# First x tile of a gated hybrid block loaded through ScalarE's DMA queue instead of SyncE's

## The chip, the cores and the metric

The kernel runs on the 8 cores of one Trainium2 chip, one launch, and every core computes its own 128 of the 1024 output rows. The metric is the device time of one execution in microseconds, that of the slowest core. Nothing is exchanged between the cores: each one loads all the data it needs from its own memory copies.

## The reference, cut to what matters

One residual block over x (1024 frames of 1024 channels), float32. A combined input projection feeds a forgetting attention of 16 heads and a gated linear recurrence; both are gated, projected, merged and projected again.

```python
h = rms_norm(x, pre_norm_w)
z = h @ w_in + b_in                      # q k v f gate_a x_r gate_r mg_a mg_r
y_a = forgetting_attention(q, k, v, log_sigmoid(f)) * silu(gate_a) @ w_branch_a
y_r = rg_lru(causal_depthwise_conv(x_r), r, i, lam) * silu(gate_r) @ w_branch_r
m = sigmoid(mg_a) * y_a + sigmoid(mg_r) * y_r
x = x + rms_norm(m @ w_out, post_norm_w)
```

## The kernel before, in words

Each core keeps the whole turned x (channels on partitions, 1024 frames along the row) as eight tiles of 128x1024, `kt` 0 to 7. A product of float32 operands is made of three passes: every operand is split into a high part (`h_hi`, `w_hi`) and the rest (`h_lo`, `w_lo`), and TensorE multiplies hi by hi, hi by lo and lo by hi. The high parts are written by ScalarE (a Copy with a scale or without), the low parts by VectorE (a subtraction). Weights come in slabs of 128x1024 through a ring of seven.

The engines' programs are written out by hand, and semaphores join them. The start of the kernel is what the change touches:

- SyncE (`load_half`, lines 317 to 319, and the calls below it, lines 321 to 329) issues, in this order: the first half of weight slab 0 (line 319, 256 KB), the first half of x tile 0 (line 322, 256 KB, semaphore `s_xt0`), its second half (line 323, 256 KB, semaphore `s_xt[0]`), the first half of slab 1 (256 KB), x tile 1 whole (line 326, 512 KB), the second halves of slabs 0 and 1, then x tiles 2 to 7 and the ring of the slabs (line 315).
- ScalarE issues one DMA, `small` (line 636, 88 KB: the per-channel tables, the pre-norm weights among them). Then it loads a table and takes one square root (line 638), and goes on in a fixed order: `first_hi(0, 0)` (line 506: the high part of slab 0's first half), `h_high_first()` (line 520: the high part of the first half of x tile 0, scaled by the pre-norm weights, so it waits for `small` and for `s_xt0`), `h_high(0)` (line 515: the second half of tile 0, waits for `s_xt[0]`), `first_hi(1, 0)` (line 506: slab 1), `x_squared(0)` (line 510), `h_high(1)` and so on, two instructions for each further tile.
- VectorE makes `w_lo` of these halves (line 865) and `h_lo` (line 878), which waits for the squares of the same tile.
- TensorE starts with `tile_part` (line 1301) for slab 0 (`xr`, into `ps_a`) and slab 1 (`k`, into `ps_b`). For each `kt` it issues passes 0 and 1 of `ps_a`, passes 0 and 1 of `ps_b`, then pass 2 of both: 12 matmuls of 128x512. The first needs only the first half of `h_hi` of tile 0, the second needs the second half.
- GpSimd waits for `small` too (line 386) and makes tables of the convolution from it.

After this start, TensorE goes through all projections, attention and recurrence; all that follows is triggered by semaphores, not by time.

Of the kernel before, what the change touches and what calls it, by code (L numbers as in the profile page):

```python
# [26 lines left out]
BANK = 512  # L27
# [84 lines left out]
def width(n):  # L112

    if FIRST["v", 0] <= n <= LAST["v", 0]:
        return min(V0_TILES, KT - (n - FIRST["v", 0]) * V0_TILES) * V0_COLS
    return D


def build(nc, xt, x, pad_mask, small_d, b_merge, post_w, gate_w, slabs, out):
# [8 lines left out]
    with ctx:  # L128
# [3 lines left out]
        def both(name, shape):  # L132

            at = nc.sbuf_base
            return sb(name, shape, f32r), nc.alloc_sbuf_tensor_at(name + "_f32", shape, f32, offset=at)

        def sem(name):
            return ctx.enter_context(nc.semaphore(name))

        h_hi = sb("h_hi", [P, KT, SEQ], f32r)  # L140
        h_lo, h_lo_f = both("h_lo", [P, KT, SEQ])
# [78 lines left out]
        s_xt = [sem(f"x_turned_in_{t}") for t in range(KT)]  # L220
        s_xt0 = sem("x_turned_in_0_first_half")
# [34 lines left out]
        def finished(engine, job):  # L256

            engine.wait_ge(s_used, LAST[job] + 1)
# [49 lines left out]
        with nc.Block() as block:  # L308

            @block.sync  # L310
            def _(sy):
                def load(n):
                    if n >= RING_LO:
                        sy.wait_ge(s_used, n - RING_LO + 1)
                    sy.dma_start(w_lo_f[:, n % RING_LO, 0:width(n)], slabs[n][:, 0:width(n)]).then_inc(w_in_sem[n % RING_LO], 16)

                def load_half(n, b, done):
                    cols = slice(b * BANK, (b + 1) * BANK)
                    sy.dma_start(w_lo_f[:, n, cols], slabs[n][:, cols]).then_inc(done, 16)

                load_half(0, 0, s_first_in[0])
                sy.dma_start(h_lo_f[:, 0, 0:BANK], xt[0][:, 0:BANK]).then_inc(s_xt0, 16)
                sy.dma_start(h_lo_f[:, 0, BANK:], xt[0][:, BANK:]).then_inc(s_xt[0], 16)
                load_half(1, 0, s_first_in[1])
                for kt in range(1, KT):
                    sy.dma_start(h_lo_f[:, kt, :], xt[kt]).then_inc(s_xt[kt], 16)
                    if kt == 1:
                        for n in range(2):
                            load_half(n, 1, w_in_sem[n])
                for n in range(2, RING):  # L330
                    load(n)
                    if n in W_OUT_AFTER:
                        g = W_OUT_AFTER.index(n)
                        if g < 2:
                            sy.wait_ge(s_k_half, 1)
                        else:
                            finished(sy, ("k", CT - 1))
                        two = slice(2 * g, 2 * g + 2)
                        sy.dma_start(wo_raw[:, two, :], slabs[FIRST["wo", 0] + 2 * g:FIRST["wo", 0] + 2 * g + 2].rearrange("k p c -> p k c")).then_inc(s_wo_in[g], 16)

                sy.wait_ge(s_ur, CT)
                sy.dma_start(x_own, x).then_inc(s_fin_in, 16)
                sy.dma_start(post_b, post_w.to_broadcast([P, D])).then_inc(s_fin_in, 16)
                for b in range(2):
                    sy.wait_ge(s_oadd, b + 1)
                    sy.dma_start(out[:, b * BANK:(b + 1) * BANK], y_out[:, b * BANK:(b + 1) * BANK]).then_inc(s_stored, 16)
                sy.wait_ge(s_stored, 32)
# [100 lines left out]
            def _(act):  # L448
# [182 lines left out]
                def w_out_hi(g):  # L631
                    two = slice(2 * g, 2 * g + 2)
                    act.wait_ge(s_wo_in[g], 16)
                    nc.scalar.activation(wo_hi[:, two, :], wo_raw[:, two, :], ACT.Copy).then_inc(s_wohi, 1)

                act.dma_start(small[:, :], small_d).then_inc(s_prm, 16)
                act.wait_ge(s_one, 1)
                nc.scalar.activation(st8[:, 2, TT:TT + 1], st8[:, 0, TT:TT + 1], ACT.Sqrt).then_inc(s_ostd, 1)

# [1038 lines left out]
```

## Time and profile before

| what | us |
| --- | --- |
| median of 3 runs | 473.52 |
| lowest and highest of them | 472.08, 475.14 |
| the profiled execution, its own time | 469.97 |
| its span on the slowest core (core 7), first to last instruction | 468.1 |
| spans of the eight cores | 461.7 to 468.1 |

The profiled execution's time is 1.9 us longer than the span of its slowest core, and 3.6 us shorter than the median of the three timed runs. All times in the rows below count from the first instruction of the core that is named.

### The profile page before, as it was taken

To read this page: it belongs to the slowest core of one execution; us is meant where nothing else is said; L and a number is where in the kernel's file an instruction comes from. 1 tells how busy PE (TensorE), PEld (TensorE's weight loads), DVE (VectorE), ACT (ScalarE), POOL (GpSimd) and SP (SyncE) were. 2 spreads that over 40 slices of the span, in tenths; PEclk is the share of its full clock that TensorE was granted. 3 is DMA by queue.
4 is the path that set the end of the run, shared out by engine and by line. 5 is a ranking of instruction groups with operands and counts; after the bars stand their busy time and mean duration, and the time that the engine had idled before them with its cause. 6 is when DMAs were issued, how large, how long until landed. Compare 5 with 4: busy or idle time off the path is not lost. (4 is left out here: it accounts for less than half of the span.)

```text
span 468.1 us, 5776 instructions; the slowest of 8 cores (461.7 to 468.1 us)
## 1 busy us (share of the span) xinstructions
PE 448.0 (96%) x2154; PEld 364.8 (78%) x2154; DVE 347.6 (74%) x406; ACT 299.6 (64%) x368; POOL 40.9 (9%) x101
## 2 busy tenths in 40 slices
PE   1999999999999999999999999999999999998995
PEld 0889988788888878887888888887888888874563
DVE  3892797888699767968679665967679665883795
ACT  4971497854966895549846684629664865584821
POOL 3114010111000010001000100001000100000000
PEclk9989999999999999999999989999999989999998
DMA  7942066455112851149301551159110640397721
GB/s 210 315 128 90 1 168 204 144 144 132 46 46 62 251 146 45 48 116 298 85 15 35 138 141 42 48 169 274 57 47 6 207 110 0 120 261 251 275 85 45
DMA packets 17771, 58.59 MB, mean 125 GB/s; under 512 B 2672, under 2 KB 2800, under 8 KB 17744
## 3 DMA queue, kind: packets, MB, share of 16 engines
q1 hardware_dynamic: 14912, 51.98, 36.1%
q0 software_dynamic: 2688, 6.16, 5.1%
q8 instruction: 17, 0.28, 0.2%
q10 hardware_dynamic: 144, 0.09, 0.2%
q14 instruction: 10, 0.08, 0.1%
HBM read 53.37 MB, written 0.72 MB: 116 GB/s over the span
## 5 line engine op out<-in xcount | busy, mean ns | idle before, releaser
L818 DVE TENSOR_TENSOR w_lo<-w_lo_f,w_hi 128x1024 fp32r<-128x1024 f32 (+2 forms) x68 | 80.5, 1204 | 18.8 <-ACT w_hi L462 18.7
L462 ACT ACTIVATE w_hi<-w_lo_f 128x1024 fp32r<-128x1024 f32 (+2 forms) x68 | 69.5, 1042 | 11.8 <-DMA w_lo_f<-in_slabs 6.2
L1301 PE MATMUL ps_b<-h_hi,w_hi 128*128 128x512 f32 x224 | 72.6, 406 | 0.0
L1301 PE MATMUL ps_b<-h_hi,w_lo 128*128 128x512 f32 x224 | 71.1, 399 | 0.0
L1301 PE MATMUL ps_b<-h_lo,w_hi 128*128 128x512 f32 x224 | 70.7, 398 | 0.0
L1301 PE MATMUL ps_a<-h_hi,w_hi 128*128 128x512 f32 x128 | 41.4, 406 | 9.9 <-ACT h_hi L520 9.9
L1301 PEld LDWEIGHTS ps_b<-h_hi,w_lo 128*128 128x128 f32 x224 | 43.4, 194 | 9.3
L1301 PEld LDWEIGHTS ps_b<-h_lo,w_hi 128*128 128x128 f32 x224 | 43.3, 193 | 9.4
L1301 PEld LDWEIGHTS ps_b<-h_hi,w_hi 128*128 128x128 f32 x224 | 41.7, 194 | 7.9 <-DVE w_lo L865 0.4
L1301 PE MATMUL ps_a<-h_lo,w_hi 128*128 128x512 f32 x128 | 40.7, 400 | 0.0
L1301 PE MATMUL ps_a<-h_hi,w_lo 128*128 128x512 f32 x128 | 40.6, 399 | 0.0
L1301 PEld LDWEIGHTS ps_a<-h_hi,w_hi 128*128 128x128 f32 x128 | 24.3, 195 | 14.7 <-issue 9.8
L1315 PE MATMUL ps_a<-w_hi,h_hi 128*128 128x512 f32 x80 | 31.5, 393 | 0.8 <-DVE w_lo L818 0.8
L917 DVE SCALAR_TENSOR_TENSOR xc<-xpad,small,xc 128x1024 f32<-128x1024 f32 x24 | 30.8, 1285 | 0.8
L1316 PE MATMUL ps_a<-w_lo,h_hi 128*128 128x512 f32 x80 | 31.3, 392 | 0.0
L1317 PE MATMUL ps_a<-w_hi,h_lo 128*128 128x512 f32 x80 | 31.3, 391 | 0.0
L1301 PEld LDWEIGHTS ps_a<-h_lo,w_hi 128*128 128x128 f32 x128 | 24.7, 194 | 5.4 <-issue 0.3
L1301 PEld LDWEIGHTS ps_a<-h_hi,w_lo 128*128 128x128 f32 x128 | 24.8, 194 | 5.2
L607 ACT ACTIVATE p_t<-ps_x 128x512 fp32r<-128x512 f32 x32 | 17.4, 596 | 15.8 <-PE ps_x L1382 15.5
L955 DVE SCALAR_TENSOR_TENSOR xc_lo_f<-xc_hi_f,xc_lo_f 128x1024 f32<-128x1024 f32 x8 | 9.8, 1224 | 23.3 <-ACT xc_hi_f L591 23.3
L599 ACT ACTIVATE probs<-ps_s,ngm 128x1024 f32<-128x1024 f32 x16 | 17.9, 1117 | 13.1 <-DVE ngm L980 13.1
L939 DVE SCALAR_TENSOR_TENSOR k_lo<-i_t,small,k_hi 64x1024 fp32r<-64x1024 f32 x16 | 20.5, 1280 | 7.7 <-ACT k_hi L541 7.4
(233 smaller groups left out, 873.5 us busy)
## 6 DMA issues: line engine op xcount, KB each, us to landing
w_lo_f<-in_slabs SPq DMA_DIRECT2D x76, 512.0 KB, 5.9
k_hi<-k_hi POOLq DMA_DIRECT2D x16, 256.0 KB, 7.3
h_lo_f<-in_slabs SPq DMA_DIRECT2D x4, 1024.0 KB, 9.9
h_lo_f<-in_xt SPq DMA_DIRECT2D x7, 512.0 KB, 11.3
w_lo_f<-in_slabs SPq DMA_DIRECT2D x4, 256.0 KB, 8.3
merge<-in_b_merge POOLq DMA_DIRECT2D x2, 512.0 KB, 6.4
w_lo_f<-in_slabs SPq DMA_DIRECT2D x2, 408.0 KB, 15.1
h_lo_f<-in_xt SPq DMA_DIRECT2D x2, 256.0 KB, 7.8
```

Of the source, the lines that this page charges most:

```text
L462: nc.scalar.activation(w_hi[:, s % RING_HI, 0:width(m)], w_lo_f[:, m % RING_LO, 0:width(m)], ACT.Copy).then_inc(s_whi, 1)
L599: nc.scalar.activation(probs[:, :], ps_s[:, :], ACT.Exp, bias=ngm[:, u:u + 1], accum_out=rs[:, u:u + 1]).then_inc(s_exp, 1)
L607: nc.scalar.activation(p_t[:, 4 * g:4 * g + 4, 0, :], four(turned_bank(g)), ACT.Copy).then_inc(s_phi, 1)
L818: nc.vector.tensor_tensor(w_lo[:, m % RING_LO, 0:width(m)], w_lo_f[:, m % RING_LO, 0:width(m)], w_hi[:, s % RING_HI, 0:width(m)].bitcast(f ...
L917: nc.vector.scalar_tensor_tensor(xc[:, :], xpad[:, j:j + SEQ], par(f"tap{j}", i), xc[:, :], ALU.mult, ALU.add).then_inc(s_conv, 1)
L939: nc.vector.scalar_tensor_tensor(k_lo[rows, h, :], kk[rows, :], par("k", i, rows), k_hi[rows, h, :].bitcast(f32), ALU.add, ALU.subtract).t ...
L955: nc.vector.scalar_tensor_tensor(s_t, a_t, 1.0, s_t, ALU.add, ALU.mult).then_inc(s_rg, 1)
L1301: last = mm(dst[:, b * BANK:(b + 1) * BANK], w[:, cols], h[:, kt, b * BANK:(b + 1) * BANK], start=(kt == 0 and p == 0), stop=(kt == KT - 1 ...
L1315: mm(dst, h_hi[:, kt, OWN], whi[:, cols], start=(kt == 0), stop=False)
L1316: mm(dst, h_hi[:, kt, OWN], wlo[:, cols], start=False, stop=False)
L1317: last = mm(dst, h_lo[:, kt, OWN], whi[:, cols], start=False, stop=(kt == KT - 1))
```

## The change

The two DMAs of x tile 0 leave SyncE's program and enter ScalarE's, one ahead of the load of `small` and one behind it. Sizes, targets and semaphores stay as they are.

```diff
                 load_half(0, 0, s_first_in[0])
-                sy.dma_start(h_lo_f[:, 0, 0:BANK], xt[0][:, 0:BANK]).then_inc(s_xt0, 16)
-                sy.dma_start(h_lo_f[:, 0, BANK:], xt[0][:, BANK:]).then_inc(s_xt[0], 16)
                 load_half(1, 0, s_first_in[1])
                 for kt in range(1, KT):
                     sy.dma_start(h_lo_f[:, kt, :], xt[kt]).then_inc(s_xt[kt], 16)
@@ scalar engine
+                act.dma_start(h_lo_f[:, 0, 0:BANK], xt[0][:, 0:BANK]).then_inc(s_xt0, 16)
                 act.dma_start(small[:, :], small_d).then_inc(s_prm, 16)
+                act.dma_start(h_lo_f[:, 0, BANK:], xt[0][:, BANK:]).then_inc(s_xt[0], 16)
                 act.wait_ge(s_one, 1)
                 nc.scalar.activation(st8[:, 2, TT:TT + 1], st8[:, 0, TT:TT + 1], ACT.Sqrt).then_inc(s_ostd, 1)
```

## Rows read from the trace of the kernel before

**Rows 1.** The page of core 7, its first line.

```profile
span 468.1 us, 5776 instructions; the slowest of 8 cores (461.7 to 468.1 us)
```

**Rows 2.** Waits of PE on core 7: us in total, times, longest.

```profile
PE ps_a L1301 <- ACT h_hi L520: 9.9, 1, 9.9
PE ps_s L1370 <- DMA k_hi<-k_hi: 1.5, 1, 1.5
...
PE ps_b L1592 <- DVE h_lo L1031: 0.2, 1, 0.2
```

**Rows 3.** Timeline of core 7, start: start us, us, engine, line, idle before.

```profile
0.73 0.41 ACTq L636 DMA_DIRECT2D small<-in_small  x1
...
0.74 0.37 SPq L319 DMA_DIRECT2D w_lo_f<-in_slabs  x1
...
1.17 0.42 SPq L322 DMA_DIRECT2D h_lo_f<-in_xt  x1
...
1.63 0.42 SPq L323 DMA_DIRECT2D h_lo_f<-in_xt  x1
...
2.10 0.43 SPq L319 DMA_DIRECT2D w_lo_f<-in_slabs  x1
...
6.65 0.63 ACT L506 ACTIVATE w_hi<-w_lo_f 128x512 fp32r<-128x512 f32 x1 [3.98 <-DMA w_lo_f<-in_slabs]
...
7.99 0.20 POOL L386 TENSOR_TENSOR sp<-small 128x8 f32<-128x8 f32 x1 [5.75 <-DMA small<-in_small]
...
8.99 0.72 ACT L520 ACTIVATE h_hi<-h_lo_f,small 128x512 fp32r<-128x512 f32 x1 [1.71 <-DMA h_lo_f<-in_xt]
...
9.62 0.72 ACT L515 ACTIVATE h_hi<-h_lo_f,small 128x512 fp32r<-128x512 f32 x1
...
9.85 1.33 PE L1301 MATMUL ps_a<-h_hi,w_hi 128*128 128x512 f32 x2 [9.85 <-ACT h_hi L520]
...
15.16 0.62 PE L1301 MATMUL ps_a<-h_hi,w_hi 128*128 128x512 f32 x2
```

**Rows 4.** Windows of core 7, 2 to 10 us; last columns PEclk, DMA share, GB/s.

```profile
2.00:3.00 1.00, 0.00 (x0) 0.00 (x0) 0.72 (x2) 0.66 (x2) 0.24 (x1) 1.00 0.51 102
3.00:5.00 2.00, 0.00 (x0) 0.00 (x0) 1.27 (x2) 0.00 (x0) 0.00 (x0) 1.00 0.95 93
5.00:7.00 2.00, 0.00 (x0) 0.00 (x0) 0.00 (x0) 0.35 (x1) 0.00 (x0) 1.00 0.70 159
7.00:8.00 1.00, 0.00 (x0) 0.00 (x0) 0.69 (x1) 0.28 (x1) 0.01 (x1) 1.00 0.98 352
8.00:9.00 1.00, 0.00 (x0) 0.00 (x0) 0.01 (x1) 0.01 (x1) 0.77 (x4) 1.00 1.04 414
9.00:10.00 1.00, 0.15 (x1) 0.18 (x1) 0.00 (x0) 1.00 (x2) 0.69 (x5) 1.00 1.01 395
```

**Rows 5.** Timeline of core 6, first landings of slab 0 and small.

```profile
3.86 0.63 ACT L506 ACTIVATE w_hi<-w_lo_f 128x512 fp32r<-128x512 f32 x1 [1.19 <-DMA w_lo_f<-in_slabs]
4.13 0.20 POOL L386 TENSOR_TENSOR sp<-small 128x8 f32<-128x8 f32 x1 [1.89 <-DMA small<-in_small]
```

**Rows 6.** Spans and clocks of the cores, core 6.

```profile
core 6: 464.6 us, clock 0.980
```

**Rows 7.** Timeline of core 6, matmuls of the first x tile and the next.

```profile
7.05 1.35 PE L1301 MATMUL ps_a<-h_hi,w_hi 128*128 128x512 f32 x2 [7.05 <-ACT h_hi L520]
...
12.65 0.62 PE L1301 MATMUL ps_a<-h_hi,w_hi 128*128 128x512 f32 x2
```

**Rows 8.** Timeline of core 1, the same matmuls, with an idle gap.

```profile
7.08 1.39 PE L1301 MATMUL ps_a<-h_hi,w_hi 128*128 128x512 f32 x2 [7.08 <-ACT h_hi L520]
...
10.14 1.22 PE L1301 MATMUL ps_b<-h_hi,w_hi 128*128 128x512 f32 x2 [0.81 <-DVE w_lo L865]
...
13.72 1.05 PE L1301 MATMUL ps_a<-h_hi,w_hi 128*128 128x512 f32 x2
14.57 0.78 PE L1301 MATMUL ps_a<-h_hi,w_lo 128*128 128x512 f32 x2
```

## The prediction

> **What bounds the kernel now.** I read the page first, then the waits of TensorE, then the timeline of the first 16 us and the windows over the same stretch. The span of the slowest core is 468.1 us [rows 1]. The waits of TensorE on it are short: 9.9 us at the very start for the first high part of x tile 0, then 1.5 us for a copy of keys, and the rest of the list goes down to 0.2 us [rows 2]. The reader is to see that after its first matmul TensorE is hardly ever held up: a start that moves by d moves the end by about d, up or down. The other cores bear that out: core 6 (same die, clock 0.980) begins the second x tile at 12.65 and ends after 464.6 us, core 7 begins it at 15.16 and ends after 468.1; 2.5 us later there, 3.5 us later at the end [rows 1, 3, 6, 7].
>
> What sets the start is a chain on the slowest core [rows 3]. SyncE issues the half of slab 0 at 0.74 us, x tile 0 at 1.17 and 1.63, slab 1 at 2.10, each issue some 0.42 us. ScalarE has slab 0 at 6.65, GpSimd has the small table at 7.99, ScalarE starts on the first half of x tile 0 at 8.99, on the second at 9.62, and TensorE starts at 9.85. So 7.8 us lie between the issue of tile 0's first half and its use, against 0.42 for an issue. The windows say why: the DMA engines move 102 GB/s at a share of 0.51 from 2 to 3 us, then 93 at 0.95 and 159 at 0.70, and only from 7 us on 352 to 414 at about 1.0 [rows 4]. From 3 us on the transfers wait for the DMA engines and not for SyncE.
>
> **The change part by part.** Nothing is removed or added in bytes. Two issues of 0.42 us go from SyncE to ScalarE.
>
> SyncE's issues. Slab 1's half goes out at about 1.17 instead of 2.10 and all behind it is 0.93 us earlier too. This is worth something only where the DMA engines had no work; they had some spare in the microsecond 2 to 3 (0.51) and little after.
>
> ScalarE's issues. The first half of x tile 0 goes out at 0.73 instead of 1.17, `small` at about 1.15 instead of 0.73, the second half at about 1.57 instead of 1.63. The table load and the square root come 0.85 us later. ScalarE then waits 3.98 us idle for slab 0 [rows 3], so this costs nothing; on core 6 that idle is 1.19 us and still covers 0.85 [rows 5]. VectorE isn't touched; GpSimd's tables start with `small`, and nobody needs them in these microseconds.
>
> The order of the bytes. This is what can cost. Two queues now share the 16 DMA engines with the same kind of packets. How they share is seen on `small` before: it is 88 KB and issued at the same moment as the 256 KB of slab 0, yet it is in use at 4.13 on core 6 where slab 0 is at 3.86, and at 7.99 on core 7 where slab 0 is at 6.65 [rows 3, 5]. Both have one piece for each of 128 partitions. So the queues take equal turns by pieces and not by bytes: a transfer of 128 pieces on one queue is done together with one of 128 pieces on the other, whatever their sizes. (The Trainium skill, page "DMA: Bandwidth & Descriptors", section "Queues, rings and completion order", says that each DMA engine goes round its rows packet by packet. Those rows agree. With one long queue first in, first out instead, the bytes ahead of tile 0 would not grow at all, and the sum would be the issue time alone.)
>
> I take the bytes that core 7 has moved from its windows [rows 4]: 0.10 MB at 3 us, 0.29 at 5, 0.61 at 7, 0.96 at 8, 1.37 at 9, 1.77 at 10.
> - Before, slab 0 and `small` (344 KB, 0.352 MB) are moved at 5.40 and slab 0 is used at 6.65: 1.25 us for the slowest piece and the semaphore. Tile 0's first half is complete with 600 KB (0.614 MB) at 7.02 and used at 8.99: 1.97 us. These two are my bounds for that lag; I take their middle, 1.6, since the new transfers lie at the same places as these.
> - After, slab 0 and the first half of tile 0 are complete together with 512 KB (0.524 MB), moved at 6.48, in use at about 8.1. `small` and slab 1 follow together: 856 KB (0.877 MB), moved at 7.77, in use at 9.0 to 9.75. The first high part of tile 0 needs `small` too, so it starts there: about 9.4 against 8.99, 0.4 us later (0 to 0.8).
> - The second half of tile 0 comes third on its queue. Either it is ahead of x tile 1, then 1112 KB (1.139 MB) are moved at 8.44; or it takes turns with the 512 KB of tile 1 and is complete with 1624 KB (1.663 MB), at 9.74. With the lag it is in use between 9.7 and 11.7; I take 10.7, the middle, since no row tells these ends apart. Before it was in use at 9.62. That is 1.1 us later (0.1 to 2.1).
>
> What lies on the path. ScalarE works strictly in order, so the second half holds up slab 1's high part, the square of tile 0 and all behind them by the same 1.1 us. TensorE would start at about 9.4 + 0.86 = 10.3 (the distance from 8.99 to 9.85), and its second matmul waits until 10.7 + 0.83 = 11.5, where the row of before makes it follow at once. The two delays are not added: the second matmul decides, and from there the order is as before. The sum is +1.1 us.
>
> Nothing later takes it back: the longest of TensorE's waits after that is 1.5 us, for a copy that itself follows from TensorE's earlier work [rows 2], so it moves along. The loads from x tile 2 on are issued a little earlier, but total bytes in front of tile 1 are the same 1624 KB.
>
> The sum against its own time: 469.97 + 1.1 = 471.1 for an execution like the profiled one, whose time is 1.9 us over its span. The median of the runs shown is 3.6 us above that execution; the same shift of 1.1 us on 473.52 gives 474.6.
>
> **The rivals.**
> 1. Issue time alone counts. If the DMA engines serve what was issued first, tile 0's first half gains 0.44 us, what is behind it up to 0.93. For it: the DMA share of 0.51 from 2 to 3 us, where earlier work could fill in. Against it: the equal turns that `small` shows, and the shares from 3 us on [rows 4, 5]. Time: 473.52 - 0.44 = 473.1, at best 472.6. (The Trainium skill, same page, section "Rules for kernel authors", says that DMAs spread over the issuing engines run on the same 16 engines, interleave, and only save the sequencer's issue time. No row before shows a large load on both queues; by that rule alone this rival's number is the most that can be gained.)
> 2. Nothing reaches the end. Tile 0's second half lands ahead of tile 1, at the low end of my bounds (+0.1), and the first half's delay is hidden behind the earlier start of the bytes: 473.5.
> 3. The clock. In the first matmuls a pair starts every 0.85 us or so with rows of 1.05, later every 0.46 with rows of 0.62. Core 1 has a gap of 0.81 us among them and still shows 1.05 at 13.72 and 0.78 at 14.57, that is 6.6 us from its first matmul at 7.08 to the second tile, where core 6 needs 5.6 (7.05 to 12.65) and core 7 needs 5.3 [rows 3, 7, 8]. The granted clock in the windows is 1.00 all the while [rows 4], so this shows in the durations alone. If my gap, about 0.7 us between the first and the second matmul, keeps TensorE at the lower of its two levels longer, it costs core 1's difference too: 1.0 us to the second tile, and some 0.4 on the next two pairs. It decides from a gap of about 0.8 us on and makes it clearly slower: 473.52 + 1.1 + 1.4 = 476.0, and with the high end of the lag (2.1) 477.0. Against it: the gap comes after one matmul only, so little of the warm stretch is lost.
> 4. The change doesn't do what it says: `small` between the halves could be late enough to hold everything; then first use is the same as in the forecast's upper bound, 475.6. I count it there.
>
> **How the numbers follow.** The forecast (later by 0.3 to 2.1 us) gets 0.47; issue time alone 0.22; nothing 0.16; the clock 0.15. The likeliest gives 474.6, with a range of its own of 473.8 to 475.6. Three timed runs of the kernel before spread from 472.08 to 475.14, so about 1% (4.7 us) is what a measurement can tell from no change, and a median can move by 1 us by itself. The range takes in rival 1 from 472.6 and rival 3 to 477.0, with part of that 1 us on the low side: 471.8 to 477.2. No mechanism that I found moves more than 3.5 us, and the gain is bounded by 0.93 us, so nearly all cases fall within 1%: faster by over 1% 0.02, within 1% 0.94, slower by over 1% 0.04, the last for rival 3 with a gap larger than my bound.
>
> **What would show each step right or wrong.** In the profile after, slab 0's high part on ScalarE should be later than 6.65 on a late core (about 8.1), `small` on GpSimd later than 7.99, line 520 at 9.0 to 9.8 and line 515 with an idle stretch before it that names the DMA of x, where it had none. TensorE should show a gap between its first and second matmul. The second x tile should begin some 1.1 us later than 15.16 in a like core. I am wrong if line 515 follows line 520 without idle time, if tile 0's first half is used before 8.5 on a core whose bytes come as slowly as core 7's, or if the span of the slowest core falls. If matmuls of the second x tile still take 1.05 for a pair on most cores, rival 3 is at work. If the start moves and the end doesn't, my reading that TensorE passes on every delay is the step that failed.

## The result and the profile after

The changed kernel took 476.23 us (median), the kernel before 473.22. The ratio is 1.0069, with a 95% interval of 1.0055 to 1.0084: 3.3 us slower, 2.6 to 4.0. The forecast was +1.1 us. The profiled execution took 477.91 us. Its granted clocks were lower than those of the execution before (0.959 to 0.992 against 0.979 to 0.993), so its whole span says less than its first 20 us; the first experiment tells how much of the loss is the clock's. In two of the three sets of runs below the chip had part of their cores at a granted clock of about 0.935 in most executions, so there I compare only pairs of neighbouring cores (0 and 1, 2 and 3, and so on) that both ran above 0.99, and take the slower core of each: "the pair figure" below is the mean of that over all such pairs, with a 95% interval.

The page of core 7, first lines (busy time, share, count of instructions):

```profile
span 475.8 us, 5776 instructions; the slowest of 8 cores (463.6 to 475.8 us)
PE 454.4 (95%) x2154; PEld 370.8 (78%) x2154; DVE 347.8 (73%) x406; ACT 299.5 (63%) x368; POOL 41.0 (9%) x101
```

The waits of TensorE on core 7, longest first (total, times, longest):

```profile
PE ps_a L1301 <- ACT h_hi L518: 10.8, 1, 10.8
PE ps_s L1418 <- ACT xpad L571: 1.6, 2, 0.9
PE ps_a L1301 <- ACT h_hi L513: 1.3, 1, 1.3
```

The first wait is 10.8 us where it was 9.9 [rows 2], and the third row is new: before, TensorE did not wait for the second half. The timeline of the same core shows where both come from (line 518 is the old 520, 513 the old 515, 504 the old 506):

```profile
0.73 0.41 ACTq L634 DMA_DIRECT2D h_lo_f<-in_xt  x1
...
0.74 0.85 SPq L319 DMA_DIRECT2D w_lo_f<-in_slabs  x2
...
1.18 0.45 ACTq L635 DMA_DIRECT2D small<-in_small  x1
...
1.64 0.42 SPq L324 DMA_DIRECT2D h_lo_f<-in_xt  x1
1.65 0.45 ACTq L636 DMA_DIRECT2D h_lo_f<-in_xt  x1
...
6.70 0.63 ACT L504 ACTIVATE w_hi<-w_lo_f 128x512 fp32r<-128x512 f32 x1 [3.07 <-DMA w_lo_f<-in_slabs]
...
9.89 0.72 ACT L518 ACTIVATE h_hi<-h_lo_f,small 128x512 fp32r<-128x512 f32 x1 [2.56 <-DMA small<-in_small]
...
10.75 0.76 PE L1301 MATMUL ps_a<-h_hi,w_hi 128*128 128x512 f32 x1 [10.75 <-ACT h_hi L518]
...
12.03 0.72 ACT L513 ACTIVATE h_hi<-h_lo_f,small 128x512 fp32r<-128x512 f32 x1 [1.42 <-DMA h_lo_f<-in_xt]
...
12.80 0.80 PE L1301 MATMUL ps_a<-h_hi,w_hi 128*128 128x512 f32 x1 [1.29 <-ACT h_hi L513]
...
17.66 0.63 PE L1301 MATMUL ps_a<-h_hi,w_hi 128*128 128x512 f32 x2
```

Against [rows 3] the reader is to see four things. SyncE's x tile 1 is issued at 1.64, at the same moment as ScalarE's second half of tile 0 (1.65). The first high part now waits for `small`, not for x, and starts at 9.89 instead of 8.99. The second starts at 12.03 instead of 9.62, with 1.42 us of idle time that names the DMA of x. And the second x tile begins at 17.66 instead of 15.16, 2.5 us later. On the eight cores line 513 starts at 11.23 to 12.72, the gap in TensorE is 1.1 to 2.1 us, and the second tile begins at 16.13 to 17.99, where before it began at 12.65 to 15.16.

When the transfers landed stands in the trace too. On core 7 these are x tile 1 on SyncE's queue and the second half of tile 0 on ScalarE's; the last figure of each is us from the issue to the landing:

```profile
L324 SPq DMA_DIRECT2D h_lo_f<-in_xt x1: 423/423/423, 1.6 to 1.6; - x1
...
DMA to landing us min/median/max: 10.2/10.2/10.2
...
L636 ACTq DMA_DIRECT2D h_lo_f<-in_xt x1: 451/451/451, 1.7 to 1.7; - x1
...
DMA to landing us min/median/max: 10.4/10.4/10.4
```

Issued at the same moment, the 512 KB and the 256 KB land at 11.8 and 12.0 us, and line 513 starts at 12.03. Before, the second half took 8.0 us from its issue at 1.63, so it landed at 9.6. On all eight cores of the changed kernel it lands 0.2 to 0.7 us behind tile 1.

The windows of core 7, as in [rows 4] (last columns PEclk, DMA share, GB/s), give the bytes moved:

```profile
2.00:3.00 1.00, 0.00 (x0) 0.00 (x0) 0.72 (x2) 0.87 (x1) 0.24 (x1) 1.00 0.87 266
3.00:5.00 2.00, 0.00 (x0) 0.00 (x0) 1.27 (x2) 0.62 (x2) 0.00 (x0) 1.00 0.92 153
5.00:7.00 2.00, 0.00 (x0) 0.00 (x0) 0.00 (x0) 0.30 (x1) 0.00 (x0) 1.00 0.84 120
7.00:8.00 1.00, 0.00 (x0) 0.00 (x0) 0.64 (x1) 0.33 (x1) 0.00 (x0) 1.00 0.97 264
8.00:9.00 1.00, 0.00 (x0) 0.00 (x0) 0.05 (x1) 0.00 (x0) 0.00 (x0) 1.00 0.96 348
9.00:10.00 1.00, 0.00 (x0) 0.00 (x0) 0.00 (x0) 0.11 (x1) 0.06 (x1) 1.00 1.04 390
```

Moved are 0.27 MB at 3 us, 0.57 at 5, 0.81 at 7, 1.08 at 8, 1.42 at 9, 1.81 at 10. Counted as the forecast counts them, 512 KB are moved at 4.7 and slab 0 is used 2.0 us later; 856 KB at 7.25 and `small` is used 2.6 us later; 1624 KB at 9.6 and the second half is used 2.4 us later. Every lag is above the 1.25 to 1.97 us that the forecast was built on.

### The profile page after: what moved, and what is told of

Its sections match the earlier page's. It is cut to its first block and busy times, and to the rows that moved or that the text cites. A ratio compares the mean times of both kernels' runs of the same rounds, so it can differ in the third digit from the quotient of the medians.

```text
span 475.8 us, 5776 instructions; the slowest of 8 cores (463.6 to 475.8 us)
## 1 busy us (share of the span) xinstructions
PE 454.4 (95%) x2154; PEld 370.8 (78%) x2154; DVE 347.8 (73%) x406; ACT 299.5 (63%) x368; POOL 41.0 (9%) x101
## 5 line engine op out<-in xcount | busy, mean ns | idle before, releaser
L1301 PE MATMUL ps_a<-h_hi,w_hi 128*128 128x512 f32 x128 | 42.7, 415 | 12.0 <-ACT h_hi L518 10.8
L1301 PE MATMUL ps_a<-h_hi,w_lo 128*128 128x512 f32 x128 | 41.7, 408 | 0.0
L1301 PEld LDWEIGHTS ps_a<-h_hi,w_hi 128*128 128x128 f32 x128 | 25.2, 202 | 17.2 <-issue 10.7
L498 ACT ACTIVATE v_st<-ps_x 128x512 fp32r<-128x512 f32 x12 | 6.5, 594 | 31.7 <-PE ps_x L1350 31.7
## 6 DMA issues: line engine op xcount, KB each, us to landing
h_lo_f<-in_slabs SPq DMA_DIRECT2D x4, 1024.0 KB, 10.3
```

Source lines behind the costliest of these rows:

```text
L498: nc.scalar.activation(v_st[:, v_slots(i), 4 * g:4 * g + 4, 0:HD], v_turned(g), ACT.Copy).then_inc(s_vhi, 1)
L1301: last = mm(dst[:, b * BANK:(b + 1) * BANK], w[:, cols], h[:, kt, b * BANK:(b + 1) * BANK], start=(kt == 0 and p == 0), stop=(kt == KT - 1 ...
```

## The experiments

**The changed kernel again, and its clock.** No edit.

> The changed kernel once more, beside the kernel before on one chip. Theory 1 (start): the whole loss is the later start of the second x tile, 2.5 to 2.8 us on the slowest cores, so the ratio is 1.005 to 1.007 and the granted clocks are as in the kernel before. Theory 2 (phase and clock): with both cores of a pair starting TensorE at the same time the granted clock goes down over the whole span; then the clocks of this kernel are lower than those of the kernel before by 0.01 or more on the same chip, and the ratio goes up to 1.01.

Ratio 1.0077 (1.0047 to 1.0106), a little above the expected 1.005 to 1.007, which the interval takes in. The pair figure is 463.96 +-0.36 us against 461.05 +-0.17 for the kernel before on the same chip: +2.9 us, at clocks above 0.99 on both sides. Theory 2 falls: the loss is there in full where the clock is the same, and about as many pairs ran above 0.99 (22 of 28, against 52 of 68 of the kernel before). The later start accounts for most of it: the second x tile begins at 15.5 to 18.2 us in the profiled execution, where it began at 12.65 to 15.16 in the one before. A third set of runs on another chip gave the same scale:

> The changed kernel, as the scale for the other two on this chip: a gap of 1.1 to 2.1 us between the first two matmuls on every core and a ratio of 1.006 to 1.008.

There the pair figure was 463.97 +-0.56 against 460.97 +-0.20, +3.0 us, and the gap between the first two matmuls was 1.1 to 2.0 us on the eight cores.

**Only the first half moved.**

```diff
-                sy.dma_start(h_lo_f[:, 0, 0:BANK], xt[0][:, 0:BANK]).then_inc(s_xt0, 16)
+                act.dma_start(h_lo_f[:, 0, 0:BANK], xt[0][:, 0:BANK]).then_inc(s_xt0, 16)
                 act.dma_start(small[:, :], small_d).then_inc(s_prm, 16)
```

> Only the first half of x tile 0 goes to ScalarE's queue, ahead of the small table; the second half stays on SyncE's. My theory (equal turns by pieces, the second half's turn with x tile 1 is the main cost): the first high part of x begins about 0.4 to 0.9 us later than in the kernel before on late cores, the second half lands with or ahead of the small table, so there is no gap between the first two matmuls; ratio 1.001 to 1.002. Rival (it is the first half and the small table behind it that cost): ratio 1.004 or more.

Pair figure 461.75 +-0.27 against 461.05 +-0.17: +0.7 us (0.4 to 1.0), a ratio of 1.0015. The timeline of core 2:

```profile
9.00 0.72 ACT L519 ACTIVATE h_hi<-h_lo_f,small 128x512 fp32r<-128x512 f32 x1 [0.78 <-DMA small<-in_small]
...
9.62 0.70 ACT L514 ACTIVATE h_hi<-h_lo_f,small 128x512 fp32r<-128x512 f32 x1
...
9.86 1.31 PE L1301 MATMUL ps_a<-h_hi,w_hi 128*128 128x512 f32 x2 [9.86 <-ACT h_hi L519]
```

`small` is now what line 519 waits for, as in the changed kernel, and the second half follows without idle time; on none of the eight cores is there a gap. The expected 0.4 to 0.9 us of delay on late cores does not stand out: line 519 starts at 7.81 to 9.23, where the late cores before had 8.34 to 8.99. So the first half's move costs little, and makes no gap.

**Only the second half moved.**

```diff
-                sy.dma_start(h_lo_f[:, 0, BANK:], xt[0][:, BANK:]).then_inc(s_xt[0], 16)
                 act.dma_start(small[:, :], small_d).then_inc(s_prm, 16)
+                act.dma_start(h_lo_f[:, 0, BANK:], xt[0][:, BANK:]).then_inc(s_xt[0], 16)
```

> Only the second half of x tile 0 goes to ScalarE's queue, behind the small table; the first half stays on SyncE's. My theory: the second half now takes turns with slab 1's half and stands in the queue behind 128 pieces only (the small table), so it is complete at about 856 to 1112 KB, before x tile 1; the first matmul is as in the kernel before (9.2 to 9.9 us on late cores), the gap to the second is under 0.5 us, ratio 0.999 to 1.002. Rival (a second half on this queue costs wherever it stands): a gap of 1 us or more as in the changed kernel, ratio 1.004 or more.

Ratio 0.9996 (0.9964 to 1.0027), pair figure 461.09 +-0.20 against 461.05 +-0.17. The timeline of core 0:

```profile
8.70 0.72 ACT L519 ACTIVATE h_hi<-h_lo_f,small 128x512 fp32r<-128x512 f32 x1 [1.20 <-DMA h_lo_f<-in_xt]
9.33 0.71 ACT L514 ACTIVATE h_hi<-h_lo_f,small 128x512 fp32r<-128x512 f32 x1
9.57 1.32 PE L1301 MATMUL ps_a<-h_hi,w_hi 128*128 128x512 f32 x2 [9.57 <-ACT h_hi L519]
```

There is no idle time ahead of line 514, and on no core a gap between the first two matmuls. The first matmul missed the expected 9.2 to 9.9 us: on the four late cores it came at 9.57 to 11.83. Core 7 was the latest of them, because its first half, still on SyncE's queue, landed only at 10.9; it was also the core with the longest span, 462.9 us. Over all its pairs the kernel lost nothing, so a second half on ScalarE's queue costs nothing by itself. Once more, beside the changed kernel:

> The kernel with only the second half of x tile 0 on ScalarE's queue once more, beside the changed kernel on one chip. My theory: no gap between the first two matmuls and a ratio of 0.999 to 1.002. Rival (its 0.9996 was a favourable chip): 1.003 or more.

Pair figure 460.93 +-0.24 against 460.97 +-0.20, again no such gap. The parts are 0.7 and 0.0 us, the whole is 2.9: the loss is in the two together, which make the second half the third transfer on its queue.

**The small table first.** The changed kernel with `small` ahead of both halves.

```diff
+                act.dma_start(small[:, :], small_d).then_inc(s_prm, 16)
                 act.dma_start(h_lo_f[:, 0, 0:BANK], xt[0][:, 0:BANK]).then_inc(s_xt0, 16)
-                act.dma_start(small[:, :], small_d).then_inc(s_prm, 16)
                 act.dma_start(h_lo_f[:, 0, BANK:], xt[0][:, BANK:]).then_inc(s_xt[0], 16)
```

> The changed kernel, but ScalarE issues the small table first, then both halves of x tile 0. My theory: the table lands with slab 0, the first half with slab 1 (856 KB), so the first matmul starts where it does in the changed kernel (9.6 to 10.8 us); the second half still is third on its queue and takes turns with x tile 1, so the gap of 1.1 to 2.1 us stays and the ratio is 1.005 to 1.008 as in the changed kernel. Rival (the table between the halves is what costs): the start is back at 9.2 to 9.9 us and the ratio under 1.003.

Pair figure 464.32 +-0.49 against 461.05: +3.3 us, as in the changed kernel. The timeline of core 0:

```profile
8.73 0.72 ACT L518 ACTIVATE h_hi<-h_lo_f,small 128x512 fp32r<-128x512 f32 x1 [1.43 <-DMA h_lo_f<-in_xt]
9.60 0.77 PE L1301 MATMUL ps_a<-h_hi,w_hi 128*128 128x512 f32 x1 [9.60 <-ACT h_hi L518]
11.28 0.72 ACT L513 ACTIVATE h_hi<-h_lo_f,small 128x512 fp32r<-128x512 f32 x1 [1.82 <-DMA h_lo_f<-in_xt]
...
12.05 0.80 PE L1301 MATMUL ps_a<-h_hi,w_hi 128*128 128x512 f32 x1 [1.69 <-ACT h_hi L513]
```

Here the first matmul is at 9.60, which both theories allow; the rival's ratio did not come. On the eight cores the first matmul is at 7.61 to 10.87 and the gap is 1.2 to 2.5 us, longer than expected on two of them. The second half, third on its queue, decides: it holds the second matmul until 10.75 to 13.25.

**x tile 1 out of the way.** The changed kernel, with one wait on SyncE. It holds back all that SyncE issues from tile 1 on, later tiles of x too.

```diff
+                sy.wait_ge(s_xt0, 16)
                 for kt in range(1, KT):
                     sy.dma_start(h_lo_f[:, kt, :], xt[kt]).then_inc(s_xt[kt], 16)
```

> The changed kernel, but SyncE waits for the first half of x tile 0 before it issues x tile 1. My theory (the second half of tile 0 is late because it takes turns with the 512 KB of x tile 1): with tile 1 out of the way the gap between the first two matmuls falls from 1.1 to 2.1 us to under 0.7 us; the first matmul stays at 9 to 10.8 us; the slower core of an undisturbed pair ends 1 to 2 us after the kernel before instead of 3 us. Rival (the second half is late because it is third on its queue, behind the table, whatever SyncE carries): the gap stays above 1.1 us and the loss stays at 3 us.

The timeline of core 4:

```profile
7.00 0.33 SPq L325 DMA_DIRECT2D h_lo_f<-in_xt  x1
...
7.95 0.72 ACT L519 ACTIVATE h_hi<-h_lo_f,small 128x512 fp32r<-128x512 f32 x1 [0.51 <-DMA small<-in_small]
...
8.58 0.71 ACT L514 ACTIVATE h_hi<-h_lo_f,small 128x512 fp32r<-128x512 f32 x1
...
8.82 1.32 PE L1302 MATMUL ps_a<-h_hi,w_hi 128*128 128x512 f32 x2 [8.82 <-ACT h_hi L519]
...
17.30 1.15 ACT L514 ACTIVATE h_hi<-h_lo_f,small 128x1024 fp32r<-128x1024 f32 x1 [1.51 <-DMA h_lo_f<-in_xt]
...
18.59 0.92 PE L1302 MATMUL ps_a<-h_hi,w_hi 128*128 128x512 f32 x2 [2.21 <-ACT h_hi L514]
```

With tile 1 held back until 7.00, the gap is gone on all eight cores and the first matmul comes at 7.84 to 9.82, earlier than the expected 9 to 10.8. That is the theory's part on the queue. Its part on the time isn't borne out: the ratio is 1.0051 (1.0024 to 1.0078), a loss of 2.4 us (1.1 to 3.7) that doesn't tell the expected 1 to 2 from the rival's 3. The trace shows where the price went: x tile 2 is late now, and TensorE waits 2.21 us for it at 18.59 on this core and 0.5 to 2.0 us on five others. What the start gained is given back at x tile 2.

**The same order of bytes on one queue.** The kernel before; the second half is issued behind x tile 1, on SyncE.

```diff
-                sy.dma_start(h_lo_f[:, 0, BANK:], xt[0][:, BANK:]).then_inc(s_xt[0], 16)
                 load_half(1, 0, s_first_in[1])
                 for kt in range(1, KT):
                     sy.dma_start(h_lo_f[:, kt, :], xt[kt]).then_inc(s_xt[kt], 16)
                     if kt == 1:
+                        sy.dma_start(h_lo_f[:, 0, BANK:], xt[0][:, BANK:]).then_inc(s_xt[0], 16)
```

> The kernel before with one order changed on SyncE's queue: the second half of x tile 0 is issued behind x tile 1; nothing more goes to ScalarE's queue. My theory (what costs is the order in which the bytes arrive, not the queue): the first matmul as in the kernel before (7.0 to 9.9 us), then a gap of 1.5 to 3 us to the second, the slower core of an undisturbed pair 2 to 3 us later than in the kernel before. Rival (it needs two large streams on two queues): no gap above 0.7 us and no loss.

Ratio 1.0073 (1.0038 to 1.0108): the changed kernel's loss, without a second queue for x. The gap is 1.7 to 3.8 us on the eight cores, longer than expected on four of them. On core 6:

```profile
9.20 0.77 PE L1301 MATMUL ps_a<-h_hi,w_hi 128*128 128x512 f32 x1 [9.20 <-ACT h_hi L520]
...
12.72 0.72 ACT L515 ACTIVATE h_hi<-h_lo_f,small 128x512 fp32r<-128x512 f32 x1 [3.66 <-DMA h_lo_f<-in_xt]
...
13.50 0.79 PE L1301 MATMUL ps_a<-h_hi,w_hi 128*128 128x512 f32 x1 [3.53 <-ACT h_hi L515]
```

So it takes no second queue: it is enough that the 512 KB of tile 1 are served ahead of the second half.

**A delay without any change to the transfers.** Three copies of 128x512 on ScalarE in the kernel before, once ahead of the first high part of x, once between the first and the second. They take 1.9 to 2.0 us together, not the expected 2.3.

```diff
+                for n in range(3):
+                    nc.scalar.activation(stage[:, :], h_lo_f[:, 0, 0:BANK], ACT.Copy).then_inc(s_idle, 1)
+                    act.wait_ge(s_idle, n + 1)
```

> The kernel before with three extra copies of 128x512 on ScalarE (each waits for the one before, some 0.75 us each, into a tile not yet used) ahead of the first high part of x. The transfers are as before; all cores of TensorE start 2.3 us later, with no gap. Theory 1 (every microsecond of start reaches the end): the cores end 2.0 to 2.5 us later. Theory 2 (the end follows the gap and the clock more than the start): under 1.5 us. The granted clocks stay as they are in both.

> The same three copies, but between the first and the second high part of x tile 0, so that TensorE runs one matmul, idles about 2 us and goes on, as in the changed kernel but with the transfers of the kernel before. Theory 1: the cores end 1.8 to 2.5 us later, as with the delay ahead of the first. Rival 3 of the prediction (a gap keeps the matmuls at the lower of the two levels longer): the matmul rows of 1.05 us for a pair last until 1 us or more further from the second matmul on than in the other kernel, and the cores end 3 us or more later.

Ahead of the first: ratio 1.0049 (1.0022 to 1.0076), +2.3 us (1.0 to 3.6) for about 2.0. Between the two: 1.0043 (1.0021 to 1.0064), +2.0 us (1.0 to 3.0). Both agree with theory 1, that a delay of the start reaches the end one for one; the intervals don't exclude 1.5 us. TensorE's lower level shows as rows of 1.05 us for a pair, the higher one as rows of 0.62. The first pair under 0.7 us comes 5.6 to 8.2 us after the first matmul with the gap (mean 6.6) and 3.5 to 5.9 without (mean 4.8), so the gap of 1.74 pushes the rise back by about its own length. The kernel with the gap is not the slower one, so nothing beyond the delay itself was found at the end. Core 7 with the gap:

```profile
9.63 0.76 PE L1305 MATMUL ps_a<-h_hi,w_hi 128*128 128x512 f32 x1 [9.63 <-ACT h_hi L521]
...
12.14 0.79 PE L1305 MATMUL ps_a<-h_hi,w_hi 128*128 128x512 f32 x1 [1.74 <-ACT h_hi L516]
...
13.58 1.05 PE L1305 MATMUL ps_b<-h_hi,w_hi 128*128 128x512 f32 x2
14.44 0.91 PE L1305 MATMUL ps_b<-h_hi,w_lo 128*128 128x512 f32 x2
...
15.18 0.64 PE L1305 MATMUL ps_a<-h_lo,w_hi 128*128 128x512 f32 x2
```

The rows of a pair go from 1.05 to 0.91 to 0.64, the higher of the two levels.

**Fewer bytes ahead of the start.** The kernel before, with all of x on SyncE; only 128 columns of slabs 0 and 1 are in front, the other 384 behind x tile 0. ScalarE and VectorE get one more small instruction for each slab, and their order at the start changes with it.

```diff
-                load_half(0, 0, s_first_in[0])
+                sy.dma_start(w_lo_f[:, 0, 0:P], slabs[0][:, 0:P]).then_inc(s_quarter_in[0], 16)
...
-                load_half(1, 0, s_first_in[1])
+                sy.dma_start(w_lo_f[:, 1, 0:P], slabs[1][:, 0:P]).then_inc(s_quarter_in[1], 16)
+                for n in range(2):
+                    sy.dma_start(w_lo_f[:, n, P:BANK], slabs[n][:, P:BANK]).then_inc(s_first_in[n], 16)
```

> The kernel before, all of x on SyncE's queue, but with fewer bytes ahead of the first matmuls: of slabs 0 and 1 only the 128 columns for x tile 0 (64 KB each) come in front, and their other 384 columns follow x tile 0. My theory (the start is set by the bytes ahead of x tile 0, and the start reaches the end one for one): 408 KB instead of 600 KB lie ahead of the first matmul, so it starts 0.5 to 1.2 us earlier than in the kernel before on late cores, and the end follows by as much: ratio 0.998 to 0.999. Rival (the pace of pieces and not of bytes counts, since 64 KB in 128 pieces take as many turns as 256 KB): no earlier start, ratio 1.000 or more, as the two extra copies on ScalarE then cost some 0.3 us each.

The start is earlier than expected, at 6.73 to 7.57 us on all eight cores, so the rival falls; but the pair figure is 461.09 +-0.28 against 460.97 +-0.20: nothing gained. On core 7:

```profile
6.64 0.72 ACT L527 ACTIVATE h_hi<-h_lo_f,small 128x512 fp32r<-128x512 f32 x1 [3.15 <-DMA h_lo_f<-in_xt]
...
11.42 1.15 ACT L522 ACTIVATE h_hi<-h_lo_f,small 128x1024 fp32r<-128x1024 f32 x1 [0.81 <-DMA h_lo_f<-in_xt]
...
12.71 0.70 PE L1317 MATMUL ps_a<-h_hi,w_hi 128*128 128x512 f32 x2 [0.73 <-ACT h_hi L522]
...
15.08 0.70 PE L1317 MATMUL ps_a<-h_lo,w_hi 128*128 128x512 f32 x2 [0.31 <-DVE h_lo L892]
```

TensorE runs into x tile 1 and waits 0.73 us here, 1.75 on core 1. That is only part of where the gain went. The trace of the second half alone on ScalarE's queue, from the same chip, serves as the scale, since that kernel is as fast as the one before; I take the later core of each pair above 0.99. The second x tile begins at 12.6 to 13.2 us here and at 14.7 to 15.5 there, 2.1 us earlier in the mean. The same matmul some 80 us into the kernel, core 7 here and core 5 there:

```profile
79.96 0.61 PE L1317 MATMUL ps_a<-h_hi,w_hi 128*128 128x512 f32 x2
```

```profile
81.50 0.62 PE L1301 MATMUL ps_a<-h_hi,w_hi 128*128 128x512 f32 x2
```

In the mean it is 1.2 us earlier at this point. At the end nothing is left: the later cores' spans are 460.5 to 461.2 us against 460.3 to 460.9. So of the 2.3 us that the start gained, about half goes in the first tiles and the rest between 80 us and the end; what takes it there stays open.

## Why the prediction was right or wrong

- **The direction and the place were right, the size was not.** The loss is where it was put: the second half of x tile 0, third on its queue, holds up ScalarE's order, and TensorE idles between its first two matmuls. The measured 476.23 us lies in the stated range, but that range was widened for other mechanisms; it is above the likeliest case's own 473.8 to 475.6, and the loss is 3.3 us where 1.1 was forecast.
- **The step that failed is the term for the second half.** The text said: "With the lag it is in use between 9.7 and 11.7; I take 10.7, the middle, since no row tells these ends apart." It was in use at 12.03 on core 7 and at 11.23 to 12.72 on the eight cores: 2.4 us after 9.62 where 1.1 was the term. That is near or past the upper bound of 11.7. Two things were mis-sized. The second half lands with tile 1 (12.0 and 11.8 us on core 7), so it is complete with the 1624 KB and not half-way to 1112; with that end and the lag of 1.6 the sum would have said 11.3. The kernel with tile 1 held back, where the gap vanished, shows the same. The other 0.7 us are the lag from bytes moved to use: 2.4 us, above both bounds taken from [rows 3, 4].
- **The first half was nearer, but late too.** It was put at 9.4 (9.0 to 9.75) and was 9.89 on core 7, 8.74 to 9.89 on the eight: 0.9 us later on core 7 where 0.4 was the term. TensorE's start was put at 10.3 and was 9.60 to 10.75; its second matmul was put at 11.5 and came at 12.80 on core 7. Slab 0's high part, put at about 8.1, came at 6.70 on core 7, hardly later than the 6.65 before, and at 6.10 to 7.73 elsewhere. That fits the bytes, which came faster from 2 to 3 us (266 GB/s against 102).
- **That the second matmul decides, and the two delays are not added,** held: the second tile starts 2.5 us later on core 7, and 2.4 is the shift of line 513.
- **That a later start reaches the end one for one** held within wide intervals: about 2.0 us of delay gave 2.3 and 2.0. The prediction said "up or down", and for an earlier start no run bears that out. In the one run that tried it, 128 columns of the slabs in front, the second x tile began 2.1 us earlier and the end did not follow; that version also has more instructions on two engines. Two cores of one execution [rows 3, 6, 7] show only that the one which starts later ends later.
- **The equal turns by pieces** were argued from `small`, and the landings show them. On each core of the changed kernel's profiled execution the first, second and third transfer of ScalarE's queue land 0.2 to 1.0 us behind the first, second and third of SyncE's, whether 256 KB stand beside 256, 88 beside 256 or 256 beside 512. With `small` issued first it lands at 6.8 us on core 0, beside slab 0 at 6.6, instead of at 9.0. The Trainium skill, page "DMA: Bandwidth & Descriptors", section "Queues, rings and completion order", states that each DMA engine goes round the queue rows that have work for it, one packet at a time; these landings agree.
- **The rivals.** Issue time alone: fell, no case gained it; moving the second half alone is at 0.9996. The Trainium skill, page "DMA: Bandwidth & Descriptors", section "Rules for kernel authors", states that spreading DMAs over the issuing engines does not help bandwidth and only saves issue time. No gain came of it here, as it says; but the spreading cost 2.9 us, through the order in which the halves were served. Nothing reaches the end: fell. The clock: the gap does delay the rise to the higher level, as it said, but no cost beyond the delay was found, so its extra 1.4 us fell. That its total of 476.0 is near the measured 476.23 is luck, and it was room made for this rival that kept the measured time inside the range.

## What to carry to other kernels

When a transfer is moved to another queue, count what is then served beside it, not only what is ahead of it: here a 256 KB half that was third on its queue landed together with 512 KB which nobody needed yet. The move of either half alone cost little or nothing (0.7 and 0.0 us), and the two together cost 2.9, so the parts should be tried alone. Look at the landings of the transfers themselves before you argue from bytes moved. And don't count on an earlier start to reach the end: in the one version that tried it, 2.1 us at the second x tile were 1.2 us at 80 us and nothing at the end.

## What the runs showed of the hardware that had not been expected

The lag from "these bytes are moved" to "the data is in use" was 1.25 and 1.97 us before and 2.0, 2.6 and 2.4 us in the changed kernel, both on core 7. Such a lag, counted from the bytes of all transfers together, hides how unevenly the parts of one transfer arrive. The trace has sixteen increments of the semaphore for each transfer, and ScalarE goes on with the last. In the changed kernel on core 7 those of slab 0 come from 3.76 to 6.67 us and those of the second half of tile 0 from 8.69 to 12.01; on core 6 those of slab 0 come from 7.26 to 7.61. Why they are spread so widely on some cores was not tried.

In the kernel before, one core of each pair started 1.1 to 2.8 us ahead of the other (7.05 and 9.85 for cores 6 and 7). In the changed kernel's first profiled execution all eight start within 1.2 us of each other, at the late cores' time, but that isn't a property of the change: in its second (`again`) they start at 8.68 to 11.15, and the cores of a pair are 0.6 to 2.5 us apart. Why one core of a pair has its first data earlier was not tried.
